# x split ahead of its squares at the begin, four banks for the first projections, and a last norm whose last tile is added on TensorE

## The edit

At the begin, the first x tile is loaded ahead of the first weights, all eight tiles and the weights of the second projection are split before any square is taken or added, and the column and the row move one projection later. The first four projections get banks 0 to 3 of their own. At the end, the square of each tile is taken right after its own residual add instead of after the next one's; GpSimd adds all but the last tile, and the square of the last tile is added by four more matmuls in the same accumulation (`pe_last_column`).

```diff
--- before.py
+++ after.py
@@ -180,8 +180,9 @@
                     continue
                 self.projections[stage].append(p)
                 if units[0][5] == P:
-                    queries = stage == "odd" and 5 <= len(self.projections[stage]) - 1 < 5 + NSA_HEADS // 2
-                    p.bank = 0 if queries else at % ring
+                    place = len(self.projections[stage]) - 1
+                    queries = stage == "odd" and 5 <= place < 5 + NSA_HEADS // 2
+                    p.bank = 0 if queries else place if stage == "even" and place < HG_HEADS else at % ring
                     at += 0 if queries else 1
                     count += 1
                     p.evacuated = count
@@ -499,7 +500,7 @@
 
 def squares_summed(m):
 
-    return 7 * m - (m >= NORM_AT["pool"])
+    return 7 * m - (m >= NORM_AT["pool"]) - (m >= NORM_AT["final"])
 
 
 def act_square(k, e, w, stage, n):
@@ -521,7 +522,7 @@
 
 def pool_square_sums(k, e, w, stage):
     m = NORM_AT[stage]
-    for n in range(1, KT - 1 if stage == "pool" else KT):
+    for n in range(1, KT - 1 if stage in ("pool", "final") else KT):
         w.wait_ge(k.S["squared"], KT * m + n + 1)
         if n > 1:
             w.wait_ge(k.S["squares_summed"], squares_summed(m - 1) + n - 1)
@@ -539,6 +540,19 @@
     w.wait_ge(k.S["column_mean"], r)
     for t in range(TT):
         total = e.matmul(k.bank[7][:, t:t + 1], k.square_sum[:, P * t:P * (t + 1)], k.ones[:, :], start=True, stop=True)
+    total.then_inc(k.S["column_summed"], 1)
+
+
+def pe_last_column(k, e, w):
+
+    m = NORM_AT["final"]
+    w.wait_ge(k.S["squares_summed"], squares_summed(m))
+    w.wait_ge(k.S["column_mean"], ROW_OF["final"])
+    for t in range(TT):
+        e.matmul(k.bank[7][:, t:t + 1], k.square_sum[:, P * t:P * (t + 1)], k.ones[:, :], start=(t == 0), stop=False)
+    w.wait_ge(k.S["squared"], KT * (m + 1))
+    for t in range(TT):
+        total = e.matmul(k.bank[7][:, t:t + 1], k.square[:, 1, P * t:P * (t + 1)], k.ones[:, :], start=False, stop=(t == TT - 1))
     total.then_inc(k.S["column_summed"], 1)
 
 
@@ -607,13 +621,15 @@
             if after == "pool":
                 w.wait_ge(k.S["pool_gains"], 1)
             e.activation(k.x_hi[:, n, :], k.residual[:, n, :], ACT.Copy, scale=x_gain(k, after, n)).then_inc(k.S["x_hi_ready"], 1)
-        if n and not last_pooled:
+        if after == "final":
+            act_norm_input(k, e, w, after, n)
+        elif n and not last_pooled:
             act_norm_input(k, e, w, after, n - 1)
         if after == "pool" and n == KT - 2:
             act_norm_input(k, e, w, after, n)
         if after == "pool" and n in POOL_GROUP_AFTER[:3]:
             act_pool_product(k, e, w, POOL_GROUP_AFTER.index(n))
-    if after != "pool":
+    if after not in ("pool", "final"):
         act_norm_input(k, e, w, after, KT - 1)
 
 
@@ -919,9 +935,10 @@
             advance(begun[1], HG_HEADS // 2 if h < 2 else 0)
 
     run(feature(0))
+    run(feature(1))
     pe_column(k, e, w, "even")
-    run(feature(1, lambda: pe_row(k, e, w, "even")))
-    for i in range(2, 8):
+    run(feature(2, lambda: pe_row(k, e, w, "even")))
+    for i in range(3, 8):
         run(feature(i))
     run_between(rest_of_projections(), levels(), 4)
     run_between(gates(), outputs(), 2)
@@ -1024,12 +1041,13 @@
             round_head(HG_HEADS + h)
 
     run(feature(0))
+    run(feature(1))
     act_column(k, e, w, "even")
-    run(feature(1, lambda: act_row(k, e, w, "even")))
+    run(feature(2, lambda: act_row(k, e, w, "even")))
     w.wait_ge(k.S["hg_bound"], 3)
     e.activation(k.hg_bound[:, 1:3, :], k.hg_bound[:, 1:3, :], ACT.Exp).then_inc(k.S["hg_bound_exp"], 1)
     for h in range(HG_HEADS):
-        if h > 1:
+        if h == HG_HEADS - 1:
             run(feature(h))
         w.wait_ge(k.S["bank_read"], projections[h].evacuated)
         e.activation(head_part(k.hg_diff, h), head_part(k.hg_diff, h), ACT.Sigmoid).then_inc(k.S["hg_sigmoid"], 1)
@@ -1210,15 +1228,16 @@
         e.tensor_scalar(rest, low, -1.0, 1.0, MUL, ADD).then_inc(k.S["hg_bound"], 1)
 
     run(feature(0))
+    run(feature(1))
     dve_column(k, e, w, "even")
-    run(feature(1))
+    run(feature(2))
     w.wait_ge(k.S["constants_loaded"], 16 * CONSTANTS)
     e.tensor_tensor(top, k.lower_bounds[:, 0, :], k.lower_bounds[:, 1, :], ALU.max).then_inc(k.S["hg_bound"], 1)
     w.wait_ge(k.S["hg_bound"], 1)
     e.tensor_tensor(e0, k.lower_bounds[:, 0, :], top, SUB).then_inc(k.S["hg_bound"], 1)
     e.tensor_tensor(e1, k.lower_bounds[:, 1, :], top, SUB).then_inc(k.S["hg_bound"], 1)
     for h in range(HG_HEADS):
-        if h > 1:
+        if h == HG_HEADS - 1:
             run(feature(h))
         f = head_part(k.hg_diff, h)
         scaled_to(f, h)
@@ -2490,9 +2509,10 @@
                 w.wait_ge(k.S["weight_lo_ready"], u - SLOTS + 1)
             e.dma_start(k.raw[:, u % SLOTS, 0:n * c], k.dram["weights"][u, :, 0:n * c]).then_inc(k.loaded[u % SLOTS], 16)
 
+    e.dma_start(k.residual[:, 0, :], k.dram["x"][0:P, :]).then_inc(k.x_loaded[0], 16)
     load(0)
     e.dma_start(k.norm_gain[:, :, :], k.dram["norm_gain"]).then_inc(k.S["gain_loaded"], 16)
-    for n in range(KT):
+    for n in range(1, KT):
         e.dma_start(k.residual[:, n, :], k.dram["x"][P * n:P * (n + 1), :]).then_inc(k.x_loaded[n], 16)
     load(1)
     e.dma_start(k.lower_bounds[:, :, :], k.dram["lower_bounds"]).then_inc(k.S["constants_loaded"], 16)
@@ -2527,20 +2547,20 @@
     pe_ffn(k, e, w, "ffn_c")
     pe_diff(k, e, w)
     pe_ffn(k, e, w, "ffn_d")
-    pe_column(k, e, w, "final")
+    pe_last_column(k, e, w)
     pe_row(k, e, w, "final")
 
 
 def scalar_program(k, e, w):
-    act_split(k, e, w, 0)
     for n in range(KT):
         w.wait_ge(k.x_loaded[n], 16)
         w.wait_ge(k.S["gain_loaded"], 16)
         e.activation(k.x_hi[:, n, :], k.residual[:, n, :], ACT.Copy, scale=k.norm_gain[:, NORM_OF["even"], n:n + 1]).then_inc(k.S["x_hi_ready"], 1)
-        if n:
-            act_square(k, e, w, "even", n - 1)
-    act_square(k, e, w, "even", KT - 1)
+        if n == 0:
+            act_split(k, e, w, 0)
     act_split(k, e, w, 1)
+    for n in range(KT):
+        act_square(k, e, w, "even", n)
     act_even(k, e, w)
     act_ffn(k, e, w, "ffn_a")
     act_odd(k, e, w)
@@ -2553,15 +2573,15 @@
 
 
 def vector_program(k, e, w):
-    dve_split(k, e, w, 0)
     for n in range(KT):
         dve_x_low(k, e, w, "even", n)
-        if n > 1:
-            dve_x_square_sum(k, e, w, n - 1)
-    dve_x_square_sum(k, e, w, KT - 1)
+        if n == 0:
+            dve_split(k, e, w, 0)
+    dve_split(k, e, w, 1)
+    for n in range(1, KT):
+        dve_x_square_sum(k, e, w, n)
     w.wait_ge(k.S["constants_loaded"], 16 * CONSTANTS)
     e.tensor_scalar(k.subln_gain[:, :], k.subln_gain[:, :], 1.0 - LAM_INIT, None, MUL).then_inc(k.S["subln_gain_ready"], 1)
-    dve_split(k, e, w, 1)
     dve_even(k, e, w)
     dve_ffn(k, e, w, "ffn_a")
     dve_odd(k, e, w)
```

## The computation

```python
def rmsnorm(x, g):
    xf = x.astype(jnp.float32)
    y = xf * lax.rsqrt(jnp.mean(xf * xf, axis=-1, keepdims=True) + RMS_EPS)
    return (y * g.astype(jnp.float32)).astype(x.dtype)

def even_mixer(h, w_in, lower_bound, hgrn_norm, ret_norm, w_out):
    hq, hf, hi, hg, rq, rk, rv, rg = split_cols(h @ w_in, EVEN_COLS)
    f = lower_bound + (1.0 - lower_bound) * jax.nn.sigmoid(hf.astype(jnp.float32))
    ...

def second_block(x, ...):
    ...
    return _rms_norm(h, final_norm)
```

## Where the time went without the edit

| what | value |
| --- | --- |
| median of 3 runs | 2448.38 us |
| the profiled execution's own time | 2449.78 us |
| its span in the trace | 2448.0 us |
| TensorE matmul busy | 2390.1 us, 98% |
| VectorE / ScalarE / GpSimd busy | 1241.6 / 862.4 / 393.0 us |
| chain that ended last | TensorE 93%, VectorE 3%, ScalarE 2%, GpSimd 1% |
| mean granted TensorE clock | 0.99 |

### Its profile

The page is one execution under the profiler, slowest core; times in us unless marked ns, Lnnn a source line. Parts: engine busy times, 40 slices in busy tenths (PEclk is TensorE's granted clock), DMA queues, the critical chain, the costliest instruction groups (busy, mean ns, idle before and its releaser), DMA issues.

```text
span 2448.0 us, 28465 instructions
## 1 busy us (share of the span) xinstructions
PE 2390.1 (98%) x11492; PEld 1895.9 (77%) x11492; DVE 1241.6 (51%) x1928; ACT 862.4 (35%) x1366; POOL 393.0 (16%) x324
## 2 busy tenths in 40 slices
PE   8999999999998999999999899999999989999997
PEld 6888788888886667788888788888877768888886
DVE  5664544333346775433333555553347875555522
ACT  5332333232246664323232433222234553232221
POOL 1210011110014542111100311110012221111101
PEclk9999999999999999999999899999999999999998
DMA  4122232322341111222333132323331102323231
GB/s 150 55 86 69 61 95 94 96 88 93 95 149 49 48 40 52 95 95 90 97 99 95 56 95 86 97 91 95 97 94 56 49 18 86 104 88 101 91 94 66
DMA packets 59890, 205.37 MB, mean 84 GB/s; under 512 B 7952, under 2 KB 8208, under 8 KB 59504
## 3 DMA queue, kind: packets, MB, share of 16 engines
q1 hardware_dynamic: 57456, 193.37, 25.3%
q0 software_dynamic: 2304, 10.19, 1.3%
HBM read 201.44 MB, written 2.10 MB: 83 GB/s over the span
## 4 chain that ended last, share of the span: by engine, by line
PE 93%; DVE 3%; ACT 2%; POOL 1%; issue 1%; DMA 0%; POOLq 0%; DVEq 0%; SPq 0%; ACTq 0%
PE bank L410 26%; PE bank L412 25%; PE bank L411 25%; PE bank L1426 2%; PE bank L460 1%; PE bank L462 1%; PE bank L461 1%; POOL square_sum L528 1%; PE bank L1399 1%; PE bank L1389 1%; PE bank L816 1%; PE bank L2049 1%; PE bank L2065 1%; PE bank L2003 1%; PE bank L1408 1%
## 5 line engine op out<-in xcount | busy, mean ns | idle before, releaser
L410 PE MATMUL bank<-x_hi,weight_hi 128*128 128x512 f32 x1824 | 741.9, 407 | 12.9 <-DVE x_lo L659 9.0
L394 DVE TENSOR_TENSOR weight_lo<-weight_raw,weight_hi 128x1024 fp32r<-128x1024 f32 (+3 forms) x372 | 464.5, 1250 | 517.4 <-ACT weight_hi L386 517.1
L411 PE MATMUL bank<-x_hi,weight_lo 128*128 128x512 f32 x1824 | 725.1, 398 | 0.0
L412 PE MATMUL bank<-x_lo,weight_hi 128*128 128x512 f32 x1824 | 724.7, 397 | 0.0
L386 ACT ACTIVATE weight_hi<-weight_raw 128x1024 fp32r<-128x1024 f32 (+3 forms) x372 | 380.8, 1025 | 438.8 <-PE bank L412 396.1
L410 PEld LDWEIGHTS bank<-x_hi,weight_hi 128*128 128x128 f32 x1824 | 345.1, 189 | 116.3 <-issue 31.0
L412 PEld LDWEIGHTS bank<-x_lo,weight_hi 128*128 128x128 f32 x1824 | 344.9, 189 | 83.9
L411 PEld LDWEIGHTS bank<-x_hi,weight_lo 128*128 128x128 f32 x1824 | 345.7, 190 | 81.2 <-issue 3.1
L528 POOL TENSOR_TENSOR square_sum<-square_sum,square 128x512 f32<-128x512 f32 x55 | 80.4, 1462 | 635.6 <-ACT square L519 633.9
L1782 POOL TENSOR_SCALAR nsa_probs<-nsa_probs,nsa_stats 128x512 f32<-128x512 f32 (+2 forms) x64 | 80.9, 1276 | 121.3 <-DVE nsa_stats L1660 121.3
L1530 ACT ACTIVATE nsa_probs<-nsa_probs,nsa_stats 128x384 f32<-128x384 f32 (+3 forms) x128 | 70.5, 553 | 51.4 <-DVE nsa_stats L1641 50.7
(11 more groups left out here) (379 smaller groups left out, 3492.8 us busy)
## 6 DMA issues: line engine op xcount, KB each, us to landing
weight_raw<-in_weights SPq DMA_DIRECT2D x332, 512.0 KB, 3.6
weight_raw<-in_weights SPq DMA_DIRECT2D x32, 384.0 KB, 3.1
nsa_bias<-in_alibi POOLq DMA_DIRECT2D x8, 512.0 KB, 4.0
residual<-in_x SPq DMA_DIRECT2D x8, 256.0 KB, 5.8
cmp_w<-in_cmp_w POOLq DMA_DIRECT2D x1, 2048.0 KB, 7.8
out<-weight_raw SPq DMA_DIRECT2D x6, 256.0 KB, 2.1
weight_raw<-in_weights SPq DMA_DIRECT2D x4, 304.0 KB, 2.9
ret_decay<-in_ret_decay POOLq DMA_DIRECT2D x1, 1024.0 KB, 5.2
```

The lines of the kernel that those rows point to most:

```text
L394: e.tensor_tensor(k.w_lo[u % SLOTS][:, 0:n * c], k.raw[:, u % SLOTS, 0:n * c], k.w_hi[u % SLOTS][:, 0:n * c].bitcast(F32), SUB).then_inc(k ...
L410: e.matmul(bank, hi[:, i, :], x_hi[at], start=(at == 0), stop=False)
L411: e.matmul(bank, lo[:, i, :], x_hi[at], start=False, stop=False)
L412: product = e.matmul(bank, hi[:, i, :], x_lo[at], start=False, stop=(at == p.tiles - 1))
```

## Forecast, written ahead of the run

TensorE, busy 98% of the span, was taken as the bound, so only its stops and half-clock stretches count. Begin about -4.0 and end -3.8 gave 2448.4 - 7.8 = 2440.6 us, range 2437.5 to 2444.5.

## On the chip

New time over old: 0.9982, so close to no change.

| | before | after |
| --- | --- | --- |
| median of 15 runs | 2449.04 us | 2444.53 us |
| lowest to highest | 2446.5 to 2451.23 | 2442.41 to 2447.03 |
| ratio | | 0.9982, 95% interval 0.9974 to 0.999 |
| span of the profiled execution | 2448.0 us | 2442.9 us |
| TensorE matmul busy | 2390.1 us | 2387.8 us |

The change takes 4.5 us off (0.18%), where 7.8 were forecast; the time lies 0.03 us above the upper end of the range. The profiled spans differ by 5.1 us.

The account below looks back on a forecast made before the run.

Parts of the forecast that it names:

- 4.0 for the begin: First projections: 2.3 us from faster x_lo tiles, 1.5 from the clock, some 0.3 from the wait before the third projection.
- The end, forecast 3.8 us: Last norm: the column ends at 2434.6 instead of 2438.2, 3.6 us earlier, and about 0.3 more from the transposes.
- The further 0.2 to 0.3, from the transposes at full clock: Behind the last norm's column: about 0.3 us more if the transposes keep the clock.
- x_lo without the sums between, and no wait in the first projection: First projection: x_lo every 0.75 us instead of about 1.3; projection and column take 8.3 us instead of 10.6, giving 2.3.
- The clock in the second projection: At 19 us, clock granted at 0.50, seven matmuls take 3.08 us; with TensorE fed through, 1.5 us of this go.
- The start itself stays, or moves later by 0.2: Before the first matmul: x tile and weights share ScalarE and VectorE in either order, so at most 0.2 us later.
- I expect the early gain to be carried through: Stages between begin and end: bound by TensorE, so the begin's gain of about 4.0 us should reach the end.
- The way in which it might have come out slower: Head chain starts about 1.5 us later, TensorE waits at level products, clock falls at both columns: 2449 us; slower given 0.04.

## Review

### Why the prediction was right at the end and wrong at the begin

The main cause of the measured 4.5 us is the end: with the new last norm alone the kernel took 2445.85 us against 2449.34, 3.5 us less. With the new begin alone it took 2448.41, 0.9 less, which its interval doesn't separate from zero. The forecast of 7.8 us was 3.8 for the end and 4.0 for the begin; nearly all that is missing is missing at the begin. There the trace shows a gain of 2.4 us, of which 0.9 went again further on. That the time lies only 0.03 us above the range is owed to the width of the range; the size was missed by 3.3 us.

- The end, forecast 3.8 us: right. GpSimd's last two sums (one is now done earlier, the other by TensorE), and the clock that fell while TensorE waited for them, left the path; from the last residual add to the first output it takes 4.26 us instead of 7.87, so 3.6. The further 0.2 to 0.3, from the transposes at full clock, didn't come in this trace: they took 1.06 us after a wait of 0.70 (1.12 before). With the end alone, and in both kernels with the table loaded early, they took 0.65.
- x_lo without the sums between, and no wait in the first projection: right. Seven x_lo took 4.72 us, and TensorE ran without a stop.
- The clock in the second projection: right. It was granted at 1.00 from 19.0 to 22.1 us, where it had been 0.50 and seven matmuls had taken 3.08 us. From the first matmul to the third projection it took 13.8 us instead of 18.5; 0.4 of the difference is the norm's row, moved behind it, and the other 4.3 are about what was forecast for the begin.
- "The start itself stays, or moves later by 0.2": this step failed. The first matmul moved from 8.38 to 10.22 us, by 1.84. Before, ScalarE's first activation waited for the first weights alone, and the load of its function table, 1.28 us, stood ahead of that wait, at 0.73 us, in time that was idle anyhow. In the changed kernel the first activation waits for the x tile and the gains, and the table load stands behind that, at 5.95 us. Then x_hi (0.72), weight_hi (1.04) and weight_lo (1.23) follow in series: 5.95 + 1.28 + 0.72 + 1.04 + 1.23 = 10.22, where they overlap by 0.1 in places and leave short gaps in others. The prediction took ScalarE's and VectorE's work on x and weights as equal in either order and had no term for the table load. With the table loaded early and no tile moved, the first matmul started at 8.79 us, 1.43 earlier, and the kernel took 2443.45; so the table load is the greater part of the slip. The other 0.4 may be the order: x, the high and the low part of the weights now stand one behind the other, 2.98 us from the split of x to the first matmul, where with the weights first it was 1.65, as these were split while x was under way. But 0.4 is less than the spread of the start: with the weights loaded and split first, three kernels started at 7.92, 8.38 and 8.83 us, as x landed earlier or later. The one of them that has the rest of the change started at 7.92 and took 2443.1. The Trainium skill, "ScalarE: Activation LUTs", What ACT_TABLE_LOAD costs, gives 1283 ns for the load, and the trace agrees with 1.28 us. It adds about 1380 ns of drain for each switch to another set of functions; here the activation begins at 7.24 us, right behind the load that ends at 7.23, and at the switch in the last norm at 2433.36 behind a load that ends at 2433.32, and the measurement decides.
- "I expect the early gain to be carried through": this failed too, by 0.9 of 2.4 us in the traces. The waits stayed as they were, but the halved-clock stretches of the stages between came out in other lengths: 3.4 us less in the odd stage, which gave 0.7 us, and 3.4 more in the pool stage, which cost 1.7. In the traces both changes come back with the begin alone and both are absent with the end alone. Why is open. It may be the moment at which the work arrives, which the begin moves, or a difference between executions, of which one was traced for each kernel. For the second speak the granted clock, which over the runs of the kernel before varied from 0.990 to 0.992, and a kernel with the new begin, the table loaded early and a tile added, whose pool stage again had 17.1 us at the half clock as before the change. The Trainium skill, "TensorE: Matmul & The Clock Gate", Part 1, says that one and the same kernel begins with 6, 11 or 14 matmuls at 1.2 GHz from run to run. No kernel was traced twice here; but two with the same instructions at the begin, differing in the address of some tiles, began 12 and 14 matmuls at the half clock, and the kernels before and after both 9.
- The way in which it might have come out slower, VectorE's and ScalarE's head chain behind a later row, did not come: the row was copied at 28.9 us instead of 25.4, 3.5 later and not 1.5, but no wait of TensorE at the level products grew.

In sum, in the profiled executions: end 3.6, begin 2.4, clock between -0.9, together 5.1; the medians say 4.5. How much of 3.5 + 0.9 is begin stays uncertain by about 2 us, the half width of the intervals.

### What to carry to other kernels

Before the first instruction of ScalarE is changed or given a further wait, look in the timeline where its table load will stand: ahead of the first transfers it cost nothing here, behind them its full 1.28 us. A gain of two or three microseconds ahead of stages whose clock falls and rises may arrive changed: here single halved stretches of 3.4 us more or less were worth 0.7 to 1.7 us each, so give such a forecast a spread of that size. And an experiment must not allocate a tile that the kernel compared with lacks, or the moved addresses may outweigh what it measures.

### What the runs showed of the hardware that was not expected

- A tile of 8 bytes per partition that nothing uses, allocated ahead of the feed-forward's tiles, made the kernel 9.3 us faster (2435.24 for 2444.53). The matmuls of the down projections then start 0.229 us apart on average instead of 0.233 (15.11 and 15.40 us for 66). So do those of the odd stage's output projection, while those of the even stage's are slower, 0.234 instead of 0.232. Why isn't known: only this one shift was run. The projections that read the x tiles, which the new tile doesn't move, start their matmuls 0.234 us apart in every kernel; whether a shift would help them was not tried.
- Starting matmuls earlier gave back only part of it. With the first one 1.43 us earlier, the third projection was 0.5 earlier, since 14 matmuls instead of 9 began at the half clock, about 0.43 us apart instead of 0.23.
- After an idle time of 2.1 us at the same place of the program, the clock halved 2.1 us after TensorE had resumed in the kernel before and 0.4 us after in the changed one, and stayed so for 6.8 and 10.2 us. Of the eight kernels traced, the three whose clock fell 1.9 to 2.5 us after TensorE resumed had the short stretch, the five at 0.1 to 1.1 us the long one.
